# A two-layer decoder trunk: turned activations kept in the mixer's buffer, and the last expert's selection turned four steps later

**Trace summary.** How to read it: one execution, slowest core, us unless ns; L and a number is a source line. 1 busy time by engine, 2 the same in 40 slices (tenths; PEclk the granted TensorE clock), 3 DMA queues, 4 the chain that set the end, 5 groups by cost and what they waited for, 6 DMA issues and landing times.

```text
span 1467.8 us, 19841 instructions
## 1 busy us (share of the span) xinstructions
PE 1410.8 (96%) x7107; PEld 1174.6 (80%) x7107; DVE 1122.0 (76%) x922; ACT 970.9 (66%) x1213; POOL 35.0 (2%) x61
## 2 busy tenths in 40 slices
PE   6998999999998999999999999999999999998997
PEld 5896799998867788878878888888888887887785
DVE  5655655444667688889888888888988888888696
ACT  6455544344545677777777777777777777777674
POOL 2000200000000000000000000000000000000100
PEclk9999999999998999999999999999999999999999
DMA  8451775555503999999999999999999999999993
GB/s 290 160 182 34 291 254 187 185 177 167 172 30 116 338 384 373 353 379 378 360 377 380 360 382 387 355 377 394 377 360 390 377 363 383 374 364 368 356 353 138
DMA packets 196344, 441.20 MB, mean 301 GB/s; under 512 B 7265, under 2 KB 33969, under 8 KB 196305
## 3 DMA queue, kind: packets, MB, share of 16 engines
q1 hardware_dynamic: 191344, 423.22, 79.4%
q0 software_dynamic: 4672, 16.42, 3.0%
q10 hardware_dynamic: 288, 1.05, 0.2%
HBM read 425.45 MB, written 15.20 MB: 300 GB/s over the span
## 4 chain that ended last, share of the span: by engine, by line
PE 87%; DMA 5%; DVE 4%; ACT 2%; issue 2%; SPq 0%; ACTq 0%; DVEq 0%
PE bank L480 27%; PE bank L481 27%; PE bank L482 27%; DMA weights_raw<-in_exp_w_down 3%; PE bank L862 1%; DMA weights_raw<-in_w_in_a 1%; ACT weights_hi L968 1%; ACT mem_probs L1040 1%; ACT swa_scores L1217 0%; DMA weights_raw<-in_exp_w_gate_up 0%; PE bank L891 0%; PE bank L500 0%; DVE weights_lo L1833 0%; DVE expert_aT L1821 0%; PE bank L835 0%
## 5 line engine op out<-in xcount | busy, mean ns | idle before, releaser
L968 ACT ACTIVATE weights_hi<-weights_raw 128x1024 fp32r<-128x1024 f32 (+1 forms) x796 | 794.8, 1052 | 286.2 <-DMA weights_raw<-in_exp_w_gate_up 154.4
L1833 DVE TENSOR_TENSOR weights_lo<-weights_raw,weights_hi 128x2048 fp32r<-128x2048 f32 x328 | 750.1, 2291 | 120.8 <-ACT weights_hi L968 119.7
L480 PE MATMUL bank<-weights_hi,hT_hi 128*128 128x512 f32 (+2 forms) x1024 | 403.6, 394 | 8.2 <-DVE weights_lo L1351 6.0
L481 PE MATMUL bank<-weights_hi,hT_lo 128*128 128x512 f32 (+2 forms) x1024 | 397.5, 388 | 0.0
L482 PE MATMUL bank<-weights_lo,hT_hi 128*128 128x512 f32 (+2 forms) x1024 | 397.4, 388 | 0.0
L480 PEld LDWEIGHTS bank<-weights_hi,hT_hi 128*128 128x128 f32 x1024 | 193.4, 189 | 47.5 <-issue 6.6
L482 PEld LDWEIGHTS bank<-weights_lo,hT_hi 128*128 128x128 f32 x1024 | 193.1, 189 | 40.8
L481 PEld LDWEIGHTS bank<-weights_hi,hT_lo 128*128 128x128 f32 x1024 | 193.4, 189 | 37.2
L1351 DVE TENSOR_TENSOR weights_lo<-weights_raw,weights_hi 128x1024 fp32r<-128x1024 f32 (+1 forms) x140 | 161.3, 1205 | 64.9 <-ACT weights_hi L968 64.7
L480 PE MATMUL bank<-weights_hi,expert_aT 128*128 128x512 f32 x448 | 178.4, 398 | 9.7 <-DVE expert_aT L1821 8.3
L481 PE MATMUL bank<-weights_hi,expert_aT 128*128 128x512 f32 x448 | 179.0, 400 | 0.0
(11 more groups left out here) (292 smaller groups left out, 1090.2 us busy)
## 6 DMA issues: line engine op xcount, KB each, us to landing
weights_raw<-in_exp_w_gate_up SPq DMA_DIRECT2D x224, 1024.0 KB, 5.2
weights_raw<-in_exp_w_down SPq DMA_DIRECT2D x112, 1024.0 KB, 5.0
weights_raw<-in_ffn_w_gate_up SPq DMA_DIRECT2D x22, 1024.0 KB, 5.1
weights_raw<-in_ffn_w_down SPq DMA_DIRECT2D x11, 1024.0 KB, 4.8
weights_raw<-in_w_in_a SPq DMA_DIRECT2D x9, 1024.0 KB, 7.4
weights_raw<-in_w_out SPq DMA_DIRECT2D x8, 1024.0 KB, 4.8
slots<-zeros POOLq DMA_DIRECT2D x16, 512.0 KB, 13.0
weights_raw<-in_w_in_b SPq DMA_DIRECT2D x6, 1024.0 KB, 5.0
```

The source lines that it names most:

```text
L480: mm(psum, st[0], mv[0], start=first, stop=False)
L481: mm(psum, st[1], mv[0], start=False, stop=False)
L968: A(whi[n % RING][:, half], raw[n % RING][:, half], ACT.Copy).then_inc(weights_hi, 1)
L1833: V.tensor_tensor(wlo[n % RING][:], raw[n % RING][:], whi[n % RING][:].bitcast(F32), SUB).then_inc(weights_lo, 1)
```

**Old kernel.**

| | before |
|---|---|
| median of 3 runs | 1469.43 us |
| lowest and highest | 1461.91 and 1470.96 us |
| profiled execution: time, span | 1469.5 us, 1467.8 us |
| TensorE matmul (PE) busy | 1410.8 us, 96% |
| TensorE weight load (PEld) busy | 1174.6 us, 80% |
| VectorE (DVE) busy | 1122.0 us, 76% |
| ScalarE (ACT) busy | 970.9 us, 66% |
| DMA | 441.20 MB, mean 301 GB/s |
| mean granted TensorE clock | 0.986 |

**Computes.**

```python
def swiglu(h, w_gate_up, w_down, d_ff):
    gu = h @ w_gate_up
    return (jax.nn.silu(gu[..., :d_ff]) * gu[..., d_ff:]) @ w_down

def moe_swiglu(h, router_w, exp_w_gate_up, exp_w_down):
    logits = (h @ router_w).astype(jnp.float32)
    top_v, top_i = lax.top_k(logits, TOP_K)
    gates = jax.nn.softmax(top_v, axis=-1)
    combine = jnp.sum(jax.nn.one_hot(top_i, N_EXPERTS) * gates[..., None], axis=-2)
    y = jnp.zeros(h.shape, jnp.float32)
    for e in range(N_EXPERTS):          # D_FF_EXPERT = 3584
        y = y + combine[..., e:e + 1] * swiglu(h, exp_w_gate_up[e], exp_w_down[e], D_FF_EXPERT)
    return y

# layer 0: x = x + mixer(x); x = x + swiglu(rms_norm(x), ..., D_FF)     # D_FF = 2816
# layer 1: x = x + mixer(x); x = x + moe_swiglu(rms_norm(x), ...)
# result: rms_norm(x, final_norm)
```

**Patch.** The high and low parts of the turned activations, in the dense stage and in the expert stage, no longer have buffers of their own: they are views of `mT`, the transposed output of the token mixer, which is not in use then. In the last expert TensorE turns the selection after the loop of steps two to five instead of before it, and ScalarE copies it out after its last full step. The four row additions on VectorE move one step later, the fourth behind the last remainder of the activation.

```diff
-        f_aT = [[sb_at(f"ffn_aT{i}_{h}", [P, 2, TOK], F32R, E0 + 16384 + i * 4096 + h * 2048) for h in range(2)]
-                for i in range(2)]
+        f_aT = [[mT[h][:, 2 * i:2 * i + 2, :] for h in range(2)] for i in range(2)]
...
-        e_aT = [sb_at(f"expert_aT{h}", [P, 4, P], F32R, E0 + 18432 + 2048 * h) for h in range(2)]
+        e_aT = [mT[0][:, 4:8, h * P:(h + 1) * P] for h in range(2)]
...
                 steps = pe.snap(t * E_STEPS)
+                with pe.Fori(2, E_STEPS - 1) as j:
+                    step(pe.snap(steps + j), par)
                 if last:
                     pe.wait_ge(pick_made, 2)
                     for b in range(TB):
                         ins = tr(bank[5][:, b * P:(b + 1) * P], pick[:, b, :], ident[:])
                     ins.then_inc(pick_turned, 1)
-                with pe.Fori(2, E_STEPS - 1) as j:
-                    step(pe.snap(steps + j), par)
                 step(pe.snap(steps + (E_STEPS - 1)), par, rows_of=None if last else t + 1)
...
-                if last:
-                    act.wait_ge(pick_turned, 1)
-                    A(pickT[:], bank[5][:, 0:TOK], ACT.Copy).then_inc(pickT_ready, 1)
                 with act.Fori(2, E_STEPS - 1) as j:
                     step(act.snap(steps + j))
                 s = act.snap(steps + (E_STEPS - 1))
                 if last:
                     step(s, 2)
+                    act.wait_ge(pick_turned, 1)
+                    A(pickT[:], bank[5][:, 0:TOK], ACT.Copy).then_inc(pickT_ready, 1)
                     down_hi(steps + E_STEPS)
...
+            def add_tokens(n):
+
+                b, i = n % TB, n // TB
+                dve.wait_ge(y_gathered, 16 * 2 * TB)
+                if i == 1:
+                    dve.wait_ge(x_final, b + 1)
+                V.scalar_tensor_tensor(x[:, b, :], y_of[b][i][:], route[:, 196 + 2 * i + b:197 + 2 * i + b],
+                                       x[:, b, :], MUL, ADD).then_inc(x_final, 1)
...
                     for j in range(3, E_STEPS):
-                        step(dve.snap(steps + j), add=j - 3, ahead=2 if j == E_STEPS - 1 else 4)
+                        step(dve.snap(steps + j), add=j - 4 if j > 3 else None, ahead=2 if j == E_STEPS - 1 else 4)
                     down_lo(steps + E_STEPS)
+                    add_tokens(3)
                     output_lo(0)
                     output_lo(1)
                     return
```

More of the change, by code:

```diff
@@ L1167, in ffn_hi @@
                 act.wait_ge(f_act_ready, steps_done + 1)
-                A(f_aT[par][0][:].rearrange("p a b -> p (a b)"), f_act[par][:], ACT.Copy).then_inc(f_hi, 1)
+                A(f_aT[par][0].rearrange("p a b -> p (a b)"), f_act[par][:], ACT.Copy).then_inc(f_hi, 1)
             assert fed[0] == U_FFN + AHEAD, fed
@@ L1265, in down_hi @@
                 act.wait_ge(e_turned, s)
-                A(e_aT[0][:], bank[2][:].rearrange("p (a b) -> p a b", a=4), ACT.Copy).then_inc(e_hi, 1)
+                A(e_aT[0], bank[2][:].rearrange("p (a b) -> p a b", a=4), ACT.Copy).then_inc(e_hi, 1)
             def gate_silu(m, s):
@@ L1563, in ffn_act @@
                 dve.wait_ge(f_hi, done)
-                V.tensor_tensor(f_aT[par][1][:].rearrange("p a b -> p (a b)"), f_act[par][:],
-                                f_aT[par][0][:].bitcast(F32).rearrange("p a b -> p (a b)"), SUB).then_inc(f_lo, 1)
+                V.tensor_tensor(f_aT[par][1].rearrange("p a b -> p (a b)"), f_act[par][:],
+                                f_aT[par][0].bitcast(F32).rearrange("p a b -> p (a b)"), SUB).then_inc(f_lo, 1)
             assert fed[0] == U_FFN + AHEAD, fed
@@ L1820, in down_lo @@
                 dve.wait_ge(e_hi, s)
-                V.tensor_tensor(e_aT[1][:], bank[2][:].rearrange("p (a b) -> p a b", a=4),
-                                e_aT[0][:].bitcast(F32), SUB).then_inc(e_lo, 1)
+                V.tensor_tensor(e_aT[1], bank[2][:].rearrange("p (a b) -> p a b", a=4),
+                                e_aT[0].bitcast(F32), SUB).then_inc(e_lo, 1)
             def output_lo(h):
@@ L1834, in split_whole, with step @@
                                 SUB).then_inc(weights_lo, 1)
-            def step(s, tokens=None, y_of=None, add=None, ahead=4):
+            def add_tokens(n):
[5 more added lines that the diff above has]
+                                       x[:, b, :], MUL, ADD).then_inc(x_final, 1)
+            def step(s, tokens=None, y_from=None, add=None, ahead=4):
                 m = s - 1
@@ L1842, in step @@
                 down_lo(s)
-                if y_of is not None:
-                    dve.wait_ge(y_free, y_of + 1)
-                    dve.wait_ge(weights_used, y_of * (6 * E_STEPS) + (U_EXP + E_UNITS + 4))
+                if y_from is not None:
+                    dve.wait_ge(y_free, y_from + 1)
+                    dve.wait_ge(weights_used, y_from * (6 * E_STEPS) + (U_EXP + E_UNITS + 4))
                     V.tensor_copy(y_sb[:, 512:D], bank[4][:]).then_inc(e_y_dve, 1)
@@ L1852, in step @@
                 if add is not None:
[L1853 to L1858, removed]
+                    add_tokens(add)
                 for u in range(12, 10 + ahead):
                     split_whole(U_EXP + u, m)
-            y_of_tokens = y_of
             def expert(t, par, last):
@@ L1882, in expert @@
                 step(dve.snap(steps + E_STEPS))
-                step(dve.snap(steps + (E_STEPS + 1)), y_of=t)
+                step(dve.snap(steps + (E_STEPS + 1)), y_from=t)
             V.sem_inc(y_free, 1)
```

**Effect.** The kernel after took 1457.66 us (median of 9 runs, 1454.93 to 1463.32) beside 1469.09 us for the kernel before (9 runs, 1461.91 to 1471.98). The prediction was 1466 us with a range of 1460 to 1471 us: the direction was right, the size too small, and the time lies outside the range.

A forecast was written before the change was run, and what follows sets the result against it. The prediction took TensorE and the weight transfers (373 GB/s) as nearly equal limits of the expert stage. Addresses and row additions counted zero, the selection's wait 3.6 us: 1469.4 - 3.6, about 1466 us, range 1460 to 1471 us.

The forecast's parts named there:

- The address change costs and brings nothing: Turned activations of dense and expert stages: new addresses alter no wait, size or engine, so 0 us.
- The selection's wait goes: Start of the last expert: TensorE's 4.77 us idle and about 1.5 us of lost clock go, at most 6.3 us.
- About half of it is given back as waits for weights: Last expert: of 6.3 us gross, 3.6 us stay, limited by DMA room; the rest returns one or two steps later.
- The named way to a longer time: Last expert: earlier loads collide with gathers, TensorE stalls twice, clock falls after each; 1.5 us more, about 1471 us.
- The row additions cost nothing: VectorE's row additions, one step later: 0 us, the last falling into 6.66 us of waiting for the last down product.

**Why the prediction had the direction right, and the cause and the size wrong.**

The main cause of the gain is the start address of the turned activations, which the prediction set to zero ("alter no wait, size or engine, so I give them zero"). With the addresses changed alone the kernel took 1456.39 us beside 1466.28 us, 10.4 us less (8.1 to 12.8 us), and kept the 4.8 us wait at the selection. The forecast gave the whole gain to the other part of the change, the selection turned four steps later. That part measured alone gave 1.6 us, between 3.8 us less and 0.6 us more, so it was luck that the forecast direction came out as clearly as it did.

- **The address change costs and brings nothing: wrong, and the step that failed.** It is true that no wait, size or engine changes, yet the pace of the matmuls does. Before, a 512-column matmul on the turned activations came every 233.4 ns, after every 227.3 ns. There are 1344 in the experts and 264 in the dense stage: 1608 x 6.1 ns = 9.8 us, which accounts for the measured gain of 10 us. The term stood in the sum as 0 us.

- **What about the address counts.** The stationary operand of a matmul is the 128 x 128 block of its weight load (PEld in the profile), here of the activations; the moving operand is the other, here 512 columns of weights. The old buffers of the activations started 32 bytes past a multiple of 512 and the weight buffers 128 bytes past one; the mixer's buffer starts at 128 too. With the activations kept contiguous in their old region and only moved so that the remainder was 128, the kernel took 1459.71 us beside 1468.91 us, 8.5 us less (5.3 to 11.6 us), and its expert matmuls came every 227.1 ns. Reusing the mixer's buffer is thus not the cause; that buffer has the right start. With the weight buffers moved to a remainder of 256 and the expert's activations too, these came every 228.3 ns while the layer input, moved by 512 bytes and so still at 128, went from 228.0 to 233.0 ns. So it is the start of one operand against the other's: not the stationary operand's own, and not the moving operand's own either, since with the weights left at 128 the pace changed with the start of the activations alone. Plain alignment is refuted as well: activations at an exact multiple of 512 bytes, beside weights at 128, took 232.8 ns.

- **The trace before had it.** With the shapes kept apart, the three passes on the expert's activations had means of 398, 400 and 394 ns, those of the same shape on the layer input 398, 391 and 391 ns:

```profile
L480 PE MATMUL bank<-weights_hi,hT_hi 128*128 128x512 f32 x992 | 394.4, 398 | 8.2 <-DVE weights_lo L1351 6.0 <-DVE hT_lo L1389 1.3 <-DVE hT_lo L1810 0.9
L481 PE MATMUL bank<-weights_hi,hT_lo 128*128 128x512 f32 x992 | 388.3, 391 | 0.0
L482 PE MATMUL bank<-weights_lo,hT_hi 128*128 128x512 f32 x992 | 388.3, 391 | 0.0
L481 PE MATMUL bank<-weights_hi,expert_aT 128*128 128x512 f32 x448 | 179.0, 400 | 0.0
```

That is 4 ns on average, and some 6 us over 1608 matmuls where TensorE is busy 96% of the span; the distances of their starts give the 6.1 ns. The prediction never compared the two. The Trainium skill's page "SBUF — State Buffer", section "Who interferes with whom", has TensorE read the moving operand and what a weight load brings in, the stationary operand, through two independent ports; by that alone their addresses would not matter to each other. The traces differ, 233.4 against 227.3 ns, and the measurement decides. Which part of the chip makes the 6 ns was not shown.

- **The selection's wait goes, at most 6.3 us (4.8 us of idle time and 1.5 us of a lower clock behind it): right for the wait.** TensorE's 4.77 us of idle time ahead of turning the selection was gone. The lower clock was gone from that place, but after the change the windows at 1375 and 1380 us had 0.93 and 0.73, which is 1.7 us of lost rate again.

- **About half of it is given back as waits for weights, 3.6 us stay: right in kind, the size not settled.** In the trace after, TensorE waited 1.37, 2.87 and 2.31 us between 1355 and 1380 us (before, 2.04 us besides the 4.77 us), and ScalarE waited 5.20 us for weights where it had waited 5.11 us. From the selection to the end the two profiled executions differ by 0.7 us (109.4 and 108.8 us), and the faster pace of at most 168 matmuls gives up to 1.0 us of that, so here nearly all of the wait's gain was given back. In the profiled execution with the schedule changed alone the clock did not fall and the same stretch took 104.5 us. Over all its executions that kernel took 1463.77 us beside 1466.28 us, 1.6 us less, between 3.8 us less and 0.6 us more; the predicted 3.6 us lie just inside the edge. The step counted windows with room in the DMA engines as time that earlier work could fill. In the trace after, the window at 1380 us moved 114 GB/s against the 360 GB/s of the next: room came up again elsewhere, where SyncE had issued no load for 6.3 us, waiting for TensorE (a load must wait for the matmuls that free its buffer).

- **The named way to a longer time (short stalls, the clock falling after each, 1471 us): seen in part.** The short stalls came, three of them, and the clock fell after the last alone; the time didn't rise.

- **The row additions cost nothing: right.** The fourth, now behind the last remainder of the activation, took 1.28 us in a stretch where VectorE then still stood idle 5.36 us (6.66 us before):

```profile
1437.57 1.28 DVE L1840 SCALAR_TENSOR_TENSOR x<-token_y,route,x 128x1024 f32<-128x1024 f32 x1
1444.20 1.29 DVE L1825 TENSOR_TENSOR mT_lo<-bank,mT_hi 128x512 fp32r<-128x512 f32 x2 [5.36 <-ACT mT_hi L1297]
```

- **The rest of the two spans.** The profiled executions differ by 12.8 us. Some of that is probably chance: from the last dense step to the first selection it took 124.3 us before and 121.0 us after, with the granted clock 0.91 from 385 to 405 us before and 1.00 from 383 to 403 us after, though of this stretch the change touched the last dense down products alone. With the addresses changed alone the same stretch took 122.4 us. TensorE's busy time fell by 15.5 us, more than the 9.8 us of the pace, and the clock differs the same way: its granted mean was 0.986 before and 0.995 after. With the addresses changed alone it was 0.988, and the busy time was 1400.3 us, 10.5 us less than before.

**What to carry to other kernels.**

Compare the mean time of matmuls of one shape across groups; a group that is 1 or 2% slower than its like at the same clock, in a kernel bound by TensorE, is a lead. With 512 float32 columns, give the stationary and the moving operand starts with the same remainder to 512 bytes (128 and 128, or 256 and 256 here); an equal remainder was worth 5 to 6 ns per matmul, 10 us in all, for no work. When a buffer is moved "for free", its new start is part of the change; and a wait taken away where transfers are nearly the limit can return elsewhere.

**What was not expected of the hardware.**

- The relation of the two starts matters: remainders that differ by 32, 96 or 128 bytes all gave the slow pace. Whether the period is 256 or 512 bytes was not told apart: no kernel had remainders to 512 that differ by 256.
- With 256 columns and the roles changed (stationary weights, moving layer input) unequal starts weren't slower: 120.2 ns with equal ones, 117.2 ns with the input at 160 and the weights at 128, 119.3 ns with 128 and 256. This was seen in traces alone.
- TensorE's slower pace was hidden in part. With the layer input off by 32 bytes the sum is 2976 x 5.9 ns = 17.6 us, and 1800 x 5.0 ns = 9.0 us for the mixer's buffer, less 1152 x 3.0 ns = 3.5 us, so 23 us; measured were 13 us, and TensorE's idle time fell from 59.7 us (1455.0 - 1395.3) to 49.9 us (1467.6 - 1417.7). Slower matmuls took up waits for weights.
